# Expert loop of a decoder block: order of the loop's loads, layout of the gate map in DRAM, and the step in which VectorE's work stands

### Which function is being tuned?

```python
q = (xt @ w_query).reshape(t, 8, 2, 64)
s = jnp.einsum('thkd,hknd->thkn', q, sub_keys)
vals, idx = lax.top_k(s, 16)
cand = vals[:, :, 0, :, None] + vals[:, :, 1, None, :]
best, pos = lax.top_k(cand.reshape(t, 8, 256), 16)
expert = i1 * 128 + i2          # i1, i2: idx of the two halves at pos
gate = jax.nn.softmax(best, axis=-1)
...
a = jnp.einsum('cd,ced->ce', xb, u_tab[eb])
w = gb * gelu(a)
out = jnp.einsum('ce,ced->cd', w, v_tab[eb])
```

### What was edited?

The gate map in DRAM is laid by block of 128 tokens, so a partition's part of a store is one run of 32 x 128 values instead of 32 runs of 128, and `wg` and the product follow that layout. SyncE's loads are written in an order of steps T: U's tiles of pair G at step 2G-6, the gate map of quad q at 4q-7, V's tiles of group g at 8g+1, x's chunk 20 steps ahead. On VectorE the product is that of the running step and the addition of the V product 8 steps back (before: one and ten steps back); TensorE's V products stand 8 steps back instead of 9. Of the `convert` transfers, the 8 of the first stage are moved to later stages.

```diff
--- before.py
+++ after.py
@@ -70,7 +70,7 @@
     hs = nc.dram_tensor("hs", [T, D], F32, kind="Internal").ap()
     xts = nc.dram_tensor("xts", [NCH, 128, 8, 512], BF16, kind="Internal").ap()
     scs = nc.dram_tensor("scs", [T, 2048], F32, kind="Internal").ap()
-    wdr = nc.dram_tensor("wdr", [NCH, 128, 128, 512], BF16, kind="Internal").ap()
+    wdr = nc.dram_tensor("wdr", [NCH, 4, 128, 128, 128], BF16, kind="Internal").ap()
     w_in_v = w_in.rearrange("(k p) n -> p k n", p=128)
 
     with contextlib.ExitStack() as st:
@@ -302,7 +302,6 @@
                                 outer(e, "ca2_step", 2 * i, CA2[:, 4 * i:4 * i + 4], 4 * i, 1, 9, Q4, Cre, Q5, Cim, ALU.add, pt1, pt2)
                             e.wait_ge(sem("ca2_step"), 16)
                             phases(e, "phase1_step", 1)
-                            convert(e, 0, 8)
                             e.wait_ge(sem("w_u_in"), 128)
 
                         @block.tensor
@@ -568,7 +567,7 @@
                             e.wait_ge(sem("u_psum"), 16)
                             load_rows(e, w_gl, w_glu.rearrange("(k p) n -> p k n", p=128), 4, "w_gl_in")
                             e.wait_ge(sem("U_in3"), 128)
-                            convert(e, 8, 18)
+                            convert(e, 0, 10)
 
 
             wgrp2 = sbuf(s1, "wgrp2", [128, 2, 8, 512], BF16)
@@ -594,7 +593,7 @@
                         load_rows(e, w_sb, w_s5b.rearrange("(k p) n -> p k n", p=128), 4, "w_sb_in")
                         load_group(e, 0)
                         load_group(e, 1)
-                        convert(e, 18, 24)
+                        convert(e, 10, 16)
 
                     @block.tensor
                     def _(e):
@@ -738,7 +737,7 @@
                             e.wait_ge(sem("bm_in%d" % (a % 2)), 16 * (a // 2 + 1))
                             e.tensor_tensor(out=BMa[a % 2], in0=BMa[a % 2], in1=maskt[:], op=ALU.add).then_inc(sem("bm_done"), 1)
                             if a >= 1:
-                                convert(e, 24 + 10 * (a - 1), 24 + 10 * a)
+                                convert(e, 16 + 12 * (a - 1), 16 + 12 * a)
 
                     @block.tensor
                     def _(e):
@@ -894,7 +893,7 @@
                         load_rows(e, w_o, w_out.rearrange("(k p) n -> p k n", p=128), 8, "w_o_in")
                         load_rows(e, wq, w_pq.rearrange("(k p) n -> p k n", p=128), 8, "wq_in")
                         e.dma_start(out=sk.rearrange("p h n -> p (h n)"), in_=skbd).then_inc(sem("sk_in"), 16)
-                        convert(e, 54, 64)
+                        convert(e, 52, 64)
                         for m in range(32):
                             n, c = m // 4, m % 4
                             cs_ = slice(c * 512, (c + 1) * 512)
@@ -1062,7 +1061,7 @@
             xc = [sbuf(s2, "xc%d" % i, [128, 8, 512], BF16) for i in range(2)]
             ug = [sbuf(s2, "ug%d" % i, [128, 8, 256], BF16) for i in range(4)]
             vg = [sbuf(s2, "vg%d" % i, [128, 4, D], BF16) for i in range(4)]
-            wg = [sbuf(s2, "wg%d" % i, [128, 4, 512], BF16) for i in range(3)]
+            wg = [sbuf(s2, "wg%d" % i, [128, 4, 4, 128], BF16) for i in range(3)]
             gl = [sbuf(s2, "gl%d" % i, [128, 512], BF16) for i in range(3)]
             hh = [sbuf(s2, "hh%d" % i, [128, 8, 512], BF16) for i in range(2)]
             acc = sbuf(s2, "acc", [128, 4, D])
@@ -1130,7 +1129,8 @@
                 if S % 8 == 0 and S >= 16:
                     e.wait_ge(sem("pv_psum"), S - 8)
                 e.wait_ge(sem("gl_done"), S + 1)
-                e.tensor_tensor(out=hh[S // 8 % 2][:, S % 8, :], in0=gl[S % 3][:], in1=wg[q % 3][:, S % 4, :], op=ALU.mult).then_inc(sem("hm_done"), 1)
+                e.tensor_tensor(out=hh[S // 8 % 2][:, S % 8, :].rearrange("p (b t) -> p b t", b=4), in0=gl[S % 3][:].rearrange("p (b t) -> p b t", b=4),
+                                in1=wg[q % 3][:, :, S % 4, :], op=ALU.mult).then_inc(sem("hm_done"), 1)
 
             def v_dve(e, V):
                 tb, dh = V % 8 // 2, V % 2
@@ -1367,8 +1367,7 @@
                         e.wait_ge(sem("w_evac"), 32 * (b + 1))
                         for d in range(ND):
                             i1s = slice(d * 128 // ND, (d + 1) * 128 // ND)
-                            e.dma_start(out=wdr[b // 4, i1s, :, (b % 4) * 128:(b % 4 + 1) * 128].rearrange("a p t -> p a t"),
-                                        in_=stage[:, i1s, :]).then_inc(sem("w_st"), 16)
+                            e.dma_start(out=wdr[b // 4, b % 4, :, i1s, :], in_=stage[:, i1s, :]).then_inc(sem("w_st"), 16)
 
             def front_dve(e, S):
                 for b, p in front(S):
@@ -1380,25 +1379,34 @@
             with nc.Block() as block:
                 @block.sync
                 def _(e):
+
+
                     e.wait_ge(sem("uv_cast"), 16 * 64)
-                    for q in range(NSTEP // 4):
-                        c, qc = q // 32, q % 32
-                        if qc == 0:
-                            if c >= 2:
-                                e.wait_ge(sem("a_psum"), 128 * (c - 1))
-                            e.dma_start(out=xc[c % 2][:], in_=xts[c]).then_inc(sem("xc_in%d" % (c % 2)), 16)
-                        for G in (2 * q, 2 * q + 1):
+                    for T in range(-8, NSTEP):
+                        if T % 128 == 108 or T == -8:
+                            c = (T + 20) // 128
+                            if c < NCH:
+                                if c >= 2:
+                                    e.wait_ge(sem("a_psum"), 128 * (c - 1))
+                                e.dma_start(out=xc[c % 2][:], in_=xts[c]).then_inc(sem("xc_in%d" % (c % 2)), 16)
+                        if T % 2 == 0 and 0 <= (T + 6) // 2 < NSTEP // 2:
+                            G = (T + 6) // 2
                             if G >= 4:
                                 e.wait_ge(sem("a_psum"), 2 * (G - 3))
                             e.dma_start(out=ug[G % 4][:].rearrange("p k n -> p (k n)"), in_=udr[(G % 64) * 128:(G % 64 + 1) * 128, :]).then_inc(sem("ug_in%d" % (G % 4)), 16)
-                        if q >= 4:
-                            e.wait_ge(sem("pv_psum"), 8 * (q // 2 - 1))
-                        e.dma_start(out=vg[q % 4][:].rearrange("p a d -> p (a d)"), in_=vdr[qc * 128:(qc + 1) * 128, :]).then_inc(sem("vg_in%d" % (q % 4)), 16)
-                        if qc == 0:
-                            e.wait_ge(sem("w_st"), 16 * ND * 4 * (c + 1))
-                        if q >= 3:
-                            e.wait_ge(sem("hm_done"), 4 * (q - 2))
-                        e.dma_start(out=wg[q % 3][:], in_=wdr[c, 4 * qc:4 * qc + 4].rearrange("a p t -> p a t")).then_inc(sem("wg_in%d" % (q % 3)), 16)
+                        if T % 4 == 1 and (T + 7) // 4 < NSTEP // 4:
+                            q = (T + 7) // 4
+                            if q % 32 == 0:
+                                e.wait_ge(sem("w_st"), 16 * ND * 4 * (q // 32 + 1))
+                            if q >= 3:
+                                e.wait_ge(sem("hm_done"), 4 * (q - 2))
+                            e.dma_start(out=wg[q % 3][:], in_=wdr[q // 32, :, :, 4 * (q % 32):4 * (q % 32) + 4, :].rearrange("b p a t -> p b a t")).then_inc(sem("wg_in%d" % (q % 3)), 16)
+                        if T % 8 == 1 and T >= 1:
+                            g = (T - 1) // 8
+                            if g >= 2:
+                                e.wait_ge(sem("pv_psum"), 8 * (g - 1))
+                            for q in (2 * g, 2 * g + 1):
+                                e.dma_start(out=vg[q % 4][:].rearrange("p a d -> p (a d)"), in_=vdr[(q % 32) * 128:(q % 32 + 1) * 128, :]).then_inc(sem("vg_in%d" % (q % 4)), 16)
                     for tb in range(4):
                         e.wait_ge(sem("out_st%d" % tb), 16 * NCH)
 
@@ -1428,12 +1436,12 @@
 
                 @block.tensor
                 def _(e):
-                    for S in range(-LEAD, NSTEP + 9):
+                    for S in range(-LEAD, NSTEP + 8):
                         if 0 <= S < NSTEP:
                             a_pe(e, S)
                         front_pe(e, S)
-                        if S >= 9:
-                            v_pe(e, S - 9)
+                        if S >= 8:
+                            v_pe(e, S - 8)
 
                 @block.scalar
                 def _(e):
@@ -1447,12 +1455,11 @@
                     e.tensor_copy(out=io[:], in_=iota_r[:])
                     e.tensor_copy(out=rows[:], in_=iota_r[:, 0:16].unsqueeze(2).to_broadcast([128, 16, 16]))
                     e.drain()
-
-                    for S in range(-LEAD, NSTEP + 10):
-                        if 1 <= S < NSTEP + 1:
-                            a_dve(e, S - 1)
-                        if S >= 10:
-                            v_dve(e, S - 10)
+                    for S in range(-LEAD, NSTEP + 8):
+                        if 0 <= S < NSTEP:
+                            a_dve(e, S)
```

(2 more changed lines are left out.)

### What does the profiler show before the change?

The page is one execution under the profiler, slowest core; times in us unless marked ns, Lnnn a source line. Parts: engine busy times, 40 slices in busy tenths (PEclk is TensorE's granted clock), DMA queues, the critical chain, the costliest instruction groups (busy, mean ns, idle before and its releaser), DMA issues.

```text
span 4128.1 us, 47032 instructions; the slowest of 8 cores (4100.6 to 4128.1 us)
## 1 busy us (share of the span) xinstructions
PE 2807.5 (68%) x13972; PEld 1310.8 (32%) x14224; DVE 2146.7 (52%) x5992; ACT 1071.5 (26%) x1773; POOL 283.3 (7%) x376
## 2 busy tenths in 40 slices
PE   1142965555598412277797787897787897788988
PEld 0111432222243111133343343343343343334433
DVE  7824234544322199975665665675565664222222
ACT  1110244444224222331231232232231232111111
POOL 7500120100220000000000000000000000000000
PEclk9765986677798655588998898899898998899999
DMA  3559978870695403256446455446556445554443
GB/s 79 77 92 120 121 95 95 105 82 1 100 141 194 168 26 87 74 182 195 152 164 203 155 204 188 159 166 202 166 191 204 154 153 183 178 185 187 153 179 138
DMA packets 453063, 587.92 MB, mean 142 GB/s; under 512 B 295120, under 2 KB 378192, under 8 KB 429776
## 3 DMA queue, kind: packets, MB, share of 16 engines
q1 hardware_dynamic: 150224, 398.66, 26.8%
q0 software_dynamic: 39424, 119.12, 19.7%
q10 hardware_dynamic: 263168, 67.11, 6.7%
HBM read 561.34 MB, written 176.16 MB: 179 GB/s over the span
## 4 chain that ended last, share of the span: by engine, by line
PE 36%; DMA 10%; ACTq 9%; DVE 6%; issue 3%; ACT 1%; SPq 0%; DVEq 0%; POOL 0%; POOLq 0%
PE P L1116 19%; PE P L1104 16%; ACTq L1370 9%; DMA wg<-wdr 8%; PE P L1317 2%; DVE acc L1143 1%; DMA wdr<-stage 1%; DMA acc<-hs 1%; DVE o L1301 0%; DVE o L1303 0%; DMA s_sb<-scs 0%; DVE o L1306 0%; ACT stage L1327 0%; DVE idxu L1164 0%; SPq L1396 0%
## 5 line engine op out<-in xcount | busy, mean ns | idle before, releaser
L1116 PE MATMUL P<-vg,hh 128*128 128x512 bf16 x3982 | 1028.3, 401 | 383.4 <-DVE acc L1143 375.0
L1104 PE MATMUL P<-xc,ug 128*128 128x512 bf16 x4017 | 993.2, 388 | 4.2 <-issue 0.2
L1124 ACT ACTIVATE gl<-P 128x512 bf16<-128x512 f32 x512 | 303.1, 597 | 1773.6 <-PE P L1104 1355.0
L1133 DVE TENSOR_TENSOR hh<-gl,wg 128x512 bf16<-128x512 bf16 x512 | 213.5, 417 | 916.0 <-DMA wg<-wdr 526.0
L1116 PEld LDWEIGHTS P<-vg,hh 128*128 128x128 bf16 x4096 | 398.4, 101 | 840.5 <-issue 476.4
L1104 PEld LDWEIGHTS P<-xc,ug 128*128 128x128 bf16 x4096 | 411.4, 101 | 519.1 <-issue 68.0
L1143 DVE TENSOR_TENSOR acc<-P,acc 128x512 f32<-128x512 f32 x512 | 351.4, 686 | 184.7 <-PE P L1116 157.4
L1317 PE MATMUL P<-o 128*128 128x128 bf16 x2048 | 210.3, 241 | 210.4 <-DVE o L1306 135.2
L1327 ACT CAST stage<-P 128x512 bf16<-128x512 f32 x512 | 288.2, 584 | 187.2 <-PE P L1317 102.0
L1317 PEld LDWEIGHTS P<-o 128*128 128x128 bf16 x2048 | 160.8, 106 | 311.5 <-issue 227.7
L1306 DVE TENSOR_TENSOR o<-o,itg 128x4096 bf16<-128x4096 bf16 x64 | 145.9, 2279 | 0.0
(11 more groups left out here) (253 smaller groups left out, 3030.0 us busy)
## 6 DMA issues: line engine op xcount, KB each, us to landing
ug<-udr SPq DMA_DIRECT2D x256, 512.0 KB, 7.5
vg<-vdr SPq DMA_DIRECT2D x128, 1024.0 KB, 9.2
wdr<-stage ACTq DMA_DIRECT2D x64, 1024.0 KB, 18.3
wg<-wdr SPq DMA_DIRECT2D x128, 512.0 KB, 10.3
udr<-peer_u POOLq DMA_DIRECT2D x32, 1024.0 KB, 51.8
vdr<-peer_v POOLq DMA_DIRECT2D x32, 1024.0 KB, 61.0
scs<-w_ga SPq DMA_DIRECT2D x16, 1024.0 KB, 5.0
s_sb<-scs POOLq DMA_DIRECT2D x16, 1024.0 KB, 6.2
```

The lines of the kernel that those rows point to most:

```text
L1104: t = e.matmul(P[S % 3][:], lhsT=ug[G % 4][:, k, (S % 2) * 128:(S % 2 + 1) * 128], rhs=xc[c % 2][:, k, :], start=k == 0, stop=k == 7)
L1116: t = e.matmul(P[3 + V % 2][:], lhsT=hh[g % 2][:, i, tb * 128:(tb + 1) * 128], rhs=vg[(2 * g + i // 4) % 4][:, i % 4, dh * 512:(dh + 1) * ...
L1124: e.activation(out=gl[S % 3][:], in_=P[S % 3][:], func=AF.Gelu).then_inc(sem("gl_done"), 1)
L1133: e.tensor_tensor(out=hh[S // 8 % 2][:, S % 8, :], in0=gl[S % 3][:], in1=wg[q % 3][:, S % 4, :], op=ALU.mult).then_inc(sem("hm_done"), 1)
```

### How long did it take before?

| | |
|---|---|
| time, median of 3 (lowest, highest) | 4135.62 us (4135.53, 4256.52) |
| profiled execution, its time / span of its slowest core | 4129.61 / 4128.1 us |
| busy PE / DVE / ACT | 2807.5 / 2146.7 / 1071.5 us |
| chain of waits: L1116, L1104, ACT's queue at L1370, load of wg | 19%, 16%, 9%, 8% |
| stores wdr<-stage: count, KB, median to landing | 64, 1024.0, 18.3 us |
| issue of one store on ACT's queue, min/median/max | 0.366/4.834/19.655 us |
| loads wg<-wdr: count, KB, median to landing | 128, 512.0, 10.3 us |
| packets of the store's queue (q10) | 263168, 67.11 MB |

### Faster or slower?

The edit saved 10.3% of the run time.

The change made the kernel faster: the ratio to the kernel before is 0.8968 (95% interval 0.8929 to 0.9006), about 3709 us against 4135.6. The medians as measured, 3775.91 and 4196.07 us, hold some executions in which cores of one die ran at a lower clock than the others; the ratios and times given here leave those out. The profiled execution took 3710.12 us, its slowest core spans 3708.4 us.

What follows compares the result with a forecast made beforehand. TensorE was taken as nearest limit, held up by ScalarE's store issue and late gate map loads. Saving 446 us in the loop, less 100 given back, plus 10 before it, nets 356: 3780 us, range 3700 to 3880.

Steps and rivals of the forecast that it cites:

- The two stalls and what is left when they go: Expert loop: ScalarE's store issue (256 us in 1500) and late gate map loads (297 us) vanish, leaving TensorE's work as limit.
- The clock: TensorE's granted clock while the router runs: from 0.91 to near the tail's 0.99, about 3.7 us of work a step.
- The gross saving: Loop of 512 steps: about 400 steps by 1.04 us and 112 tail steps by 0.27 us, together 446 us.
- The give-back: Loop: 0.2 us a step lost to VectorE's uneven work and closer dependencies, 100 us with the changes of chunk.
- VectorE's lumps: Loop: VectorE's work, 3.0 us of a 3.8 us step, comes unevenly and may delay TensorE with less slack.
- The store's issue should cost little: ScalarE's gate map stores in the loop: 8 KB runs instead of 256-byte ones make issuing cheap; no separate size given.
- Strongest way to the other side: Router's part of the loop: VectorE stalls TensorE and lowers its clock, 5.0 us a step, about 4220 us; slowdown chance 0.02.
- Outside the loop: Converts shifted to later stages: nothing, within 20 us; shorter stores before the loop may save 10 us.

### Why was the prediction right in direction and size, and which terms missed?

**The main cause.** The kernel took 0.8968 of its time before (about 3709 us from 4136) because two stalls of the expert loop went at once. With only the loads' order changed it took 0.9301, with only the gate map's layout changed 4075 to 4086 us against 4130 (1.1 to 1.4% less), with both 0.8921. The order is the larger part. Before, the load of the gate map came in SyncE's queue behind a load of V's tiles, and the queue stood 757 of 1200 us at the wait ahead of that one, until a V product had freed the buffer. Each late load held VectorE and then TensorE for some 7 us, three times in 32 steps. With the new order alone, no wait for the gate map was left. The layout's part, 0.9301 to 0.8921 or about 157 us, is to be had only once the loads are in order. With the layout changed alone there is a fourth late load of the gate map in each 32 steps, of 15 to 16 us, where ScalarE's 28 us had been.

**The two stalls and what is left when they go: right.** The prediction said that ScalarE's stand at its stores (28 us each) and the late gate map bound the loop, and that TensorE's own work would bound it afterwards. After the change no wait for the gate map is in the trace of 1200 us of the loop, ScalarE's waits for its own issue fell from 200 to 16 us, and TensorE is busy 478 of 500 us.

**The clock: right.** It was forecast to rise from 0.91 to the tail's 0.99 without the stalls; it rose to 0.98. The rows show what a stall costs beyond its length. In the kernel before, TensorE stood idle while ScalarE issued a store, and the eight matmuls of the next V product took 3.57 us at a granted clock of 0.50 (1.2 GHz), where such a group takes 1.73 at full clock (2.4 GHz). In the kernel after, the group behind a wait for the staging buffer took 3.41 us, at 0.50 too. Behind the shorter waits for the gate map it took between 1.9 and 3.2 us.

**The gross saving: right in sum, by two misses that cancel.** 446 us were summed for both stalls, and the kernel with order and layout alone, and nothing else of the change, saved 446 us of the loop (2333 to 1887). But 400 steps by 1.04 us were taken for the part in which the router runs, 416 us. Its last store comes after 368 of the 512 additions, and up to there 396 us were saved (4.85 us a step before, 3.77 with order and layout). The 144 steps of the tail brought 50 us and not 30: a step there took 3.46 us in the kernel after where 3.6 were forecast. The clock alone does not give the forecast step either: 3.94 x 0.91/0.99 is 3.62, the prediction took 3.7, and TensorE was busy 1175/317 = 3.71 us a step.

**The give-back: wrong in size and in kind.** 100 us (0.2 us a step) were taken off for VectorE's lumps and the changes of chunk, and this is most of why the net came to 356 us and the measured gain to 427. The time lay near the low end of the range, 9 us above it. What the nearer steps cost was about 42 us: 0.9022 against 0.8921 with the old steps, loop 1930 against 1887 us. And VectorE is not where it shows: TensorE's waits for the addition are 16 us in 1200 (11 with the old steps). What grew is the wait of the gate map's product for the copy into the staging buffer, 31 against 8 us, because the store of the block before mostly takes 20 to 22 us from its last issue to leave the buffer instead of 17 to 21. In those 1200 us nine steps fewer were done (308 against 317), some 34 us, and the two waits make 28 of them. This was in no term of the sum. Why the store leaves later with the nearer steps is not shown; a V load lands in 9.0 us instead of 7.5, so the transfers meet more, but no run separates that.

**"The store's issue should cost little": right in outcome, incomplete in mechanism.** With 8 KB runs an issue takes 0.66 us in the median instead of 4.8. But the stand at the issue was mostly the time of the data leaving: with the new order and scattered stores it was 21 of the 28 us until the four stores had left. Issued from GpSimd, with ScalarE free, the 256-byte runs gave 0.941, worse than 0.9301 from ScalarE, since the staging buffer then came free only after 34 us and TensorE waited 119 us in 1200 for it. From that same queue the long runs gave 3737 us against 3889, nearly the 157 us that they brought on ScalarE's. So most of what the layout brought hangs on the length of the runs, whichever engine issues them. The queue is not without effect: with the long runs GpSimd's was some 50 us slower than ScalarE's (3737 against 3687 us), and part of its 34 us is its own, as the DMA engines had run nearly empty when it issued its fourth store. How much ScalarE's stand costs apart from the buffer is therefore open. The Trainium skill, "DMA: Bandwidth & Descriptors", section "Issuing engines are not separate DMA queues", says that issuing from several engines saves only the sequencer's time, since all transfers run on the same 16 engines; this case agrees in that freeing ScalarE's sequencer made nothing faster, 0.941 against 0.9301.

**Strongest way to the other side.** A slowdown by VectorE's lumps, 5.0 us a step, was given 2%. A step took 3.90 us.

**Outside the loop.** The converts were priced at nothing within 20 us and shorter stores before the loop at 10 us. The loop begins 15 us earlier than before, at 1756 us; with all else of the change and the converts in their old stages it began at 1764. These are single executions on different cores and chips, and kernels with the old converts began anywhere from 1764 to 1772 us (1790 with scattered stores from GpSimd), so how the 15 us divide is open.

### What carries over to other kernels?

In a queue that serves several buffers in order, write each load at the step in which its own buffer comes free: one load placed behind a later wait delays all that follow, and here that was 7% of the kernel. When the waits view shows two stalls in the same period, their sums do not tell what each returns alone (256 us of waits for issue in 1500, and 44 to 55 us back in the whole kernel): remove both before judging either. A store that empties a single buffer costs what it takes to leave that buffer beyond the time until the buffer is written again (here the copies of the next block come five steps later), so lay the target out for long runs first, before moving the issue to another engine. A second staging buffer would act on the same wait; no run here has one.

### What did the runs show of the hardware?

A queue that issues scattered stores is held once the first is in: the four 1 MB stores of a block took 0.37, 8.34, 8.40 and 4.20 us to issue with 256-byte runs, and 0.33, 0.94 and 1.21 us for three of them with 8 KB runs. Short runs also take more time of the 16 DMA engines. The store's queue (q10) in 23 us of one scattered store (packets, MB, share of 16 engines), in the kernel with only the loads' order changed, and in 30 us around one long-run store of the kernel after:

```profile
q10 hardware_dynamic: 11935, 3.05, 56.5%
```

```profile
q10 hardware_dynamic: 576, 4.19, 33.2%
```

That is 0.565 x 23/3.05 = 4.3 us of all engines a MB against 0.332 x 30/4.19 = 2.4, both beside the loads of another queue. The Trainium skill, "DMA: Bandwidth & Descriptors", section "Specifications", gives 512 bytes as the least size for full rate; the two figures agree with it, for 256-byte and 8 KB runs. GpSimd's queue issued three scattered stores in 5.1 us and then stood 20 us before the fourth, until the DMA engines had almost run empty, and so took 34 us for what left from ScalarE's in 28.
